# A backbone layer on eight cores: head 0's gate products run per channel block beside the modulation, splits and decays get places of their own in the order of steps, and weight units lie contiguous in device memory

## What was changed

Head 0's `f` and `b` products are taken out of the list and run per channel block (`first_gates`), placed among the modulation's products. The units of `f` and `b` of a head are one unit of 256 columns, `fb`. Tokens and the first three modulation units are loaded in turn, and most of the small tables after the last modulation unit. On ScalarE and VectorE, modulation and the parts of `hT` are ordered between the splits. All lower parts of `hT` are written by VectorE (GpSimd wrote the even blocks before), and GpSimd copies `hown` from `hT`. Splits and decays become steps of their own, with split buffers by a table (`slot_of`). A unit is one run of 8 KB per partition in device memory; the host packs it so. The same products are computed.

```diff
 def first_steps():
 
-    steps, waiting, own = [], [], iter(units_of("hq", "q", "zH", "zA", "gA", "gH"))
+    steps, own = [], iter(units_of("hq", "q", "zH", "zA", "gA", "gH"))
+    split, waiting = iter(units_of("hq", "q", "zH", "zA", "gA", "gH")), []
 
     def step(*what):
         steps.append(what)
+
+    def flush():
         while waiting:
-            steps.append(("join",) + waiting.pop())
+            step("join", *waiting.pop())
 
     def product():
+        flush()
         what = next(own)
         step("own", *what)
         waiting.append(what)
 
-    for h in range(HEADS):
+    def split_next():
+        what = next(split, None)
+        if what is not None:
+            step("split", *what)
+
+    step("split", "fb", 1)
+    split_next()
+    step("f", 0)
+    step("b", 0)
+    step("decays_f", 0)
+    split_next()
+    step("f", 1)
+    step("b", 1)
+    step("decays_f", 1)
+    split_next()
+    product()
+    split_next()
+    product()
+    step("split", "fb", 2)
+    product()
+    product()
+    flush()
+    step("decays_b", 0)
+    split_next()
+    step("split", "fb", 3)
+    for h in range(2, HEADS):
         step("f", h)
+        flush()
+        step("scan", h - 2)
+        if h == 2:
+            step("decays_b", 1)
+        else:
+            step("decays_f", h - 1)
+            step("decays_b", h - 1)
         product()
-        if h < 2:
-            product()
+        split_next()
         step("b", h)
+        flush()
         product()
-        if h == 0:
-            product()
-        if h > 0:
-            step("scan", h - 1)
+        split_next()
+        step("split", *(("fb", h + 2) if h + 2 < HEADS else ("k", h + 2 - HEADS)))
         if h == 4:
             step("qss")
         if h == 5:
             step("qrot")
+    step("scan", HEADS - 2)
+    step("decays_f", HEADS - 1)
+    step("decays_b", HEADS - 1)
...
-UNITS = list(MOD)
-for _s in STEPS:
-    if _s[0] in ("f", "b"):
-        UNITS.append(_s)
-    elif _s[0] == "own":
-        UNITS.append(_s[1:])
-    elif _s[0] == "k" and _s[1] % 3 == 0:
-        UNITS.append(("k", _s[1] // 3))
+UNITS = MOD[:4] + [("fb", 0)] + MOD[4:]
+UNITS += [_s[1:] for _s in STEPS if _s[0] == "split"]
 UNITS += units_of("gv", "i")
 UNITS += TAIL
 
...
+        RAW.append((0, 1, 2, RING, 0, 1, 2, RING, 0)[_n])
...
+def slot_of(what, u):
+
+    if what == "mod":
+        return MOD.index((what, u)) % 2
+    if what in ("fb", "k"):
+        return 0 if u % 2 else 2
+    if what == "hq":
+        return (1, 2, 0, 1)[u]
+    return 1
+
+
...
+            return a["w_fb"][u] if what in GATES else a["w_units"][PACKED.index(n)]
...
-            sp.dma_start(small[:], a["small"]).then_inc(small_in, 16)
-
-            for i in range(TILES // 2):
+            sp.dma_start(small[:, 0:SMALL_FIRST], a["small"][:, 0:SMALL_FIRST]).then_inc(small_in, 16)
+
+            def tokens_load(i):
                 sp.dma_start(xt[:, 2 * i:2 * i + 2, :],
                              a["tokens"][2 * i * P:(2 * i + 2) * P, :].rearrange("(t p) d -> p t d", p=P)
                              ).then_inc(x_in[i], 16)
+
             for n in range(len(UNITS)):
+                if n < TILES // 2:
+                    tokens_load(n)
...
-                src, w = unit_source(n)
-                sp.dma_start(wraw[RAW[n]][:, :, 0:w], src).then_inc(raw_in[RAW[n]], 16)
-                if UNITS[n] == ("f", 0):
+                sp.dma_start(wraw[RAW[n]][:].rearrange("p k c -> p (k c)"), unit_source(n)).then_inc(raw_in[RAW[n]], 16)
+                if UNITS[n] == MOD[-1]:
+                    sp.dma_start(small[:, SMALL_FIRST:], a["small"][:, SMALL_FIRST:]).then_inc(tables_in, 16)
...
+            def gate_f_block(h, k):
+
+                def toks(part):
+                    return hT[:, k, part, :].rearrange("p (a b) -> p a b", b=TC)[:, 0::2, :]
+                w = split_buffer(split_index("fb", h))
+                return mm3(ps[0].rearrange("p (a b) -> p a b", b=TC), w[:, 0, k, 0:P], w[:, 1, k, 0:P],
+                           toks(0), toks(1), k == 0, k == KB - 1)
+
+            def gate_b_block(h, k, bank, t):
+                w = split_buffer(split_index("fb", h))
+                return mm3(PS[:, bank, 0:t.stop - t.start], w[:, 0, k, P:UC], w[:, 1, k, P:UC],
+                           hT[:, k, 0, t], hT[:, k, 1, t], k == 0, k == KB - 1)
...
+            def first_gates(k):
+
+                if k == 0:
+                    lo_wait(pe, split_index("fb", 0))
+                h_wait(pe, k)
+                last = gate_f_block(0, k)
+                if k == KB - 1:
+                    last.then_inc(f_ready, 1)
+                gate_b_block(0, k, 1, slice(0, TL))
+                last = gate_b_block(0, k, 2, slice(TL, T))
+                if k == KB - 1:
+                    last.then_inc(b_ready, 1)
...
-            for t in range(4):
-                x_transposes(t)
+            x_transposes(0)
+            x_transposes(1)
             pe.wait_ge(sc_ready, 1)
-            for o, (_, u) in enumerate(MOD):
-                mod_product(u)
-                if o == 0:
-                    x_transposes(4)
-                    x_transposes(5)
-                if o > 0:
-                    mod_join(MOD[o - 1][1])
-            mod_join(MOD[-1][1])
+            mod_product(MOD[0][1])
+            mod_join(MOD[0][1])
+            x_transposes(2)
+            x_transposes(3)
+            mod_product(MOD[1][1])
+            mod_join(MOD[1][1])
+            x_transposes(4)
+            x_transposes(5)
+            mod_product(MOD[2][1])
+            mod_join(MOD[2][1])
+            mod_product(MOD[3][1])
+            first_gates(0)
+            mod_join(MOD[3][1])
+            first_gates(1)
+            mod_product(MOD[4][1])
+            mod_product(MOD[5][1])
+            mod_join(MOD[4][1])
+            first_gates(2)
+            mod_join(MOD[5][1])
+            mod_product(MOD[6][1])
+            first_gates(3)
+            mod_product(MOD[7][1])
+            mod_join(MOD[6][1])
+            first_gates(4)
+            mod_join(MOD[7][1])
+            for k in range(5, KB):
+                first_gates(k)
...
-            n_mod = len(MOD)
-            for m in range(n_mod):
-                split_hi(m)
-                if m == 3:
-                    xT_copy(4)
-                    xT_copy(5)
-                if m >= 2:
-                    prod_copy(*MOD[m - 2])
+            def mod_hi(o):
+                split_hi(split_index(*MOD[o]))
+
+            squares(0)
+            mod_hi(0)
+            squares(1)
+            prod_copy(*MOD[0])
+            mod_hi(1)
+            squares(2)
+            prod_copy(*MOD[1])
+            mod_hi(2)
+            xT_copy(4)
+            mod_hi(3)
+            xT_copy(5)
+            prod_copy(*MOD[2])
             modulate(0)
+            split_hi(split_index("fb", 0))
             modulate(1)
-            prod_copy(*MOD[-2])
+            prod_copy(*MOD[3])
+            mod_hi(4)
+            mod_hi(5)
+            prod_copy(*MOD[4])
             modulate(2)
-            prod_copy(*MOD[-1])
             modulate(3)
-            split_hi(n_mod)
-            for k in range(4, KB):
-                modulate(k)
-            for m in range(n_mod + 1, n_mod + SLOTS):
-                split_hi(m)
+            mod_hi(6)
+            prod_copy(*MOD[5])
+            mod_hi(7)
+            prod_copy(*MOD[6])
+            modulate(4)
+            modulate(5)
+            prod_copy(*MOD[7])
+            modulate(6)
+            modulate(7)
...
+            def h_parts(k):
                 dve.wait_ge(h_ready, k + 1)
-                v.tensor_copy(hown[:, k, 0, :], htmp[:, k % 4, 0:TOK])
                 v.tensor_copy(hT[:, k, 0, :], htmp[:, k % 4, :]).then_inc(h_hi, 1)
-
-            def h_lower_odd(k):
...
+            def mod_lo(o):
+                split_lo(split_index(*MOD[o]))
 
             x_diag(0)
-            x_diag(1)
+            mod_lo(0)
             xT_copy(0)
             xT_copy(1)
-            x_diag(2)
-            split_lo(0)
+            x_diag(1)
+            mod_lo(1)
             xT_copy(2)
             xT_copy(3)
-            for m in range(1, len(MOD)):
-                split_lo(m)
-                if m == 4:
-                    mod_finish(0)
+            x_diag(2)
+            mod_finish(0)
+            mod_lo(2)
+            mod_lo(3)
+            h_parts(0)
+            split_lo(split_index("fb", 0))
+            h_parts(1)
+            mod_lo(4)
             mod_finish(1)
-            h_parts(0)
-            h_parts(1)
+            mod_lo(5)
+            h_parts(2)
+            h_parts(3)
+            mod_lo(6)
+            mod_lo(7)
             mod_finish(2)
-            h_parts(2)
+            h_parts(4)
+            h_parts(5)
             mod_finish(3)
-            h_parts(3)
-            split_lo(len(MOD))
...
+            for k in range(KB):
+                pool.wait_ge(h_lo, k + 1)
```

(142 more changed lines are left out.)

85 lines of the change are left out of this document (14 added, 71 removed).

## The computation

```python
mod = jax.nn.silu(c) @ w_mod[l] + b_mod[l]
shift, scale, gate = jnp.split(mod[:, None, :], 3, axis=-1)
h = _rms(x, norm_gain[l]) * (1.0 + scale) + shift
hc = _rms(ctx, norm_gain[l]) * (1.0 + scale_c) + shift_c
f_l = _log_forget(h @ _cols(W, "hgrn_f_fwd"), lb_f)   # 8 heads x 128, also b_l, and f_c, b_c of hc
b_l = _log_forget(h @ _cols(W, "hgrn_f_bwd"), lb_b)
o_h, o_hc = _hgrn2_bidir(q_h, f_l, b_l, v_hl, q_hc, f_c, b_c, v_hc)  # products of gates over the tokens
o_a = _diff_attention(q_l, jnp.concatenate([k_c, k_l], axis=3), jnp.concatenate([v_c, v_l], axis=2), lam)
y = _merge(h, W, o_a, o_h, lam_init, subln_g, hgrn_g, w_ba, w_bh, w_o)
x = x + gate * y
```

## Where the time went without the edit

| what | before |
|---|---|
| median of 3 runs | 524.6 us (524.22 to 524.68) |
| profiled execution, its own time | 528.24 us |
| span of the slowest core (0) in the profile | 526.7 us |
| TensorE matmul busy | 478.5 us (91%), 3224 instructions |
| VectorE busy | 335.1 us (64%) |
| ScalarE busy | 239.9 us (46%) |
| DMA, hardware queue | 80656 packets, 76.05 MB, 48.3% of 16 engines |
| a unit of `w_in`, 1024 KB, from issue to landing | 6.5 us (median) |

### Its profile

How to read it: one execution, slowest core, us unless ns; L and a number is a source line. 1 busy time by engine, 2 the same in 40 slices (tenths; PEclk the granted TensorE clock), 3 DMA queues, 4 the chain that set the end, 5 groups by cost and what they waited for, 6 DMA issues and landing times.

```text
span 526.7 us, 8818 instructions; the slowest of 8 cores (520.1 to 526.7 us)
## 1 busy us (share of the span) xinstructions
PE 478.5 (91%) x3224; PEld 428.2 (81%) x3224; DVE 335.1 (64%) x488; ACT 239.9 (46%) x334; POOL 93.3 (18%) x84
## 2 busy tenths in 40 slices
PE   0797489799999999999999999998999999989777
PEld 0775369688989888989999999996888888879767
DVE  1477997577776799778485757475654212486864
ACT  2576834734425453364073544265332202557651
POOL 0200420000000000000459772324000000034230
PEclk9998689989999999999999999999999999989898
DMA  7999328845544645457505050500225052877950
GB/s 219 308 273 272 102 70 246 234 126 182 153 137 129 193 121 160 125 183 215 160 2 161 1 161 1 161 0 2 67 94 161 18 162 81 247 230 206 266 169 21
DMA packets 80697, 76.60 MB, mean 145 GB/s; under 512 B 1360, under 2 KB 79632, under 8 KB 80656
## 3 DMA queue, kind: packets, MB, share of 16 engines
q1 hardware_dynamic: 80656, 76.05, 48.3%
HBM read 75.79 MB, written 0.26 MB: 144 GB/s over the span
## 4 chain that ended last, share of the span: by engine, by line
PE 69%; DVE 10%; DMA 6%; issue 5%; ACT 4%; SPq 3%; POOL 1%; DVEq 0%; ACTq 0%; POOLq 0%
PE PS L434 14%; PE PS L435 14%; PE PS L436 14%; PE PS L447 5%; PE PS L448 5%; DMA wraw_more<-w_mod 5%; DVE wsplit L1086 3%; SPq L414 3%; PE PS L515 3%; PE PS L499 2%; ACT wsplit L808 2%; PE PS L716 2%; PE PS L579 2%; PE PS L531 2%; PE PS L578 2%
## 5 line engine op out<-in xcount | busy, mean ns | idle before, releaser
L1086 DVE TENSOR_TENSOR wsplit<-wraw,wsplit 128x2048 fp32r<-128x2048 f32 (+1 forms) x57 | 114.9, 2024 | 43.8 <-ACT wsplit L808 42.8
L808 ACT ACTIVATE wsplit<-wraw 128x2048 fp32r<-128x2048 f32 (+1 forms) x58 | 97.3, 1679 | 16.4 <-DMA wraw<-w_in 9.6
L434 PE MATMUL PS<-hT,wsplit 128*128 128x512 f32 (+1 forms) x192 | 71.3, 372 | 6.8 <-DVE wsplit L1086 6.5
L435 PE MATMUL PS<-hT,wsplit 128*128 128x512 f32 (+1 forms) x192 | 69.7, 363 | 0.0
L436 PE MATMUL PS<-hT,wsplit 128*128 128x512 f32 (+1 forms) x192 | 69.5, 362 | 0.0
L434 PE MATMUL PS<-wsplit,hT 128*128 128x256 f32 x192 | 55.3, 288 | 0.0
L436 PE MATMUL PS<-wsplit,hT 128*128 128x256 f32 x192 | 54.3, 283 | 0.0
L435 PE MATMUL PS<-wsplit,hT 128*128 128x256 f32 x192 | 54.3, 283 | 0.0
L447 PE MATMUL PS<-wsplit,hown 128*128 128x256 f32 x192 | 47.2, 285 | 3.2 <-DVE wsplit L1086 3.2
L434 PEld LDWEIGHTS PS<-hT,wsplit 128*128 128x128 f32 x192 | 37.3, 194 | 13.3 <-issue 8.2
L448 PE MATMUL PS<-wsplit,hown 128*128 128x256 f32 x192 | 46.1, 280 | 0.0
(11 more groups left out here) (253 smaller groups left out, 1045.0 us busy)
## 6 DMA issues: line engine op xcount, KB each, us to landing
wraw<-w_in SPq DMA_DIRECT2D x35, 1024.0 KB, 6.5
wraw<-w_mod SPq DMA_DIRECT2D x10, 1024.0 KB, 10.0
wraw<-w_f SPq DMA_DIRECT2D x8, 512.0 KB, 4.3
wraw<-w_b SPq DMA_DIRECT2D x8, 512.0 KB, 4.2
xt<-tokens SPq DMA_DIRECT2D x3, 1024.0 KB, 12.3
wraw<-w_br_hgrn SPq DMA_DIRECT2D x3, 1024.0 KB, 7.4
wraw<-w_br_attn SPq DMA_DIRECT2D x3, 1024.0 KB, 6.4
wraw<-w_out SPq DMA_DIRECT2D x3, 1024.0 KB, 7.4
```

The lines of the kernel that those rows point to most:

```text
L434: mm(dst, xh, yh, start=first, stop=False)
L435: mm(dst, xh, yl, start=False, stop=False)
L808: f(split_buffer(m)[:, 0, :, 0:w], wraw[RAW[n]][:, :, 0:w], ACT.Copy).then_inc(hi_ready, 1)
L1086: v.tensor_tensor(s[:, 1, :, 0:w], wraw[RAW[n]][:, :, 0:w], s[:, 0, :, 0:w].bitcast(F32), ALU.subtract).then_inc(lo_dve, 1)
```

## Timing with the edit

Run time went up by 5.3%.

The kernel after took 555.0 us (median of 5 runs, 547.9 to 556.3) against 524.6 us before: 5.3% slower, ratio 1.0532 [1.0441, 1.0623]. In each of these five runs between two and eight cores ran at a mean TensorE clock of 0.90 to 0.92 while the others held 0.95 or more, and this also befalls single runs of the kernel before.

What follows compares the result with a forecast made beforehand. Loading was taken to bound the kernel to about 48 us, VectorE and ScalarE's chain until hT at 71.9 us, then TensorE. Gains 8.8 + 10 + 3 less 1.5 and 2.5, about 18 us, gave 507 us, between 499 and 515.

Steps and rivals of the forecast that it cites:

- Small new waits in the heads: In the first heads, decays and splits together ask much of VectorE; priced at 2 to 3 us of new waits.
- The stall at 100 to 110 us goes: A stall leaving TensorE 3.1 us idle at a clock of 0.85 goes with the ordered splits, a gain of 3 us.
- Head 0's `b` products move into idle time: Head 0's b products, from 79.43 to 88.23 us, move from TensorE's full stretch into the idle one, gaining 8.8 us.
- longer waiting for head 1's split: First product after head 0 needs fb 1's split, about 4 us, some 2.5 already paid before; 1.5 us in the sum.
- `hT` finished at 61 to 62 us: Landing near 48 us, then splits, product, join and last two blocks, about 13 us; in place of 71.9, gaining 10 us.
- The layout counts for nothing: Contiguous units may land a little sooner, but the DMA engines are already full at 278 GB/s; counted as nothing.
- The way to the slower side: Head 0 blocks waiting for VectorE hold up modulation products; hT ends near 80 us, time 529 us; chance of slower 0.04.

## Review

### Why the prediction was wrong

The prediction was 507 us (499 to 515), from a sum of 18 us gained. Measured were 555.0 us, and 545.7 us in a repeat with every core at a mean clock of 0.95 or more, against 527.4 us for the kernel before in the same rounds. The main cause lies in the splits, the steps in which ScalarE and then VectorE make the two parts of a weight unit that TensorE multiplies by. From the second group of own-token units on, these units share one split buffer, so the split of the next one can be made only between two products, and the list puts VectorE's forward and backward decays (some 9.5 us of work) ahead of it. With the backward decays alone moved behind that split the kernel took 534.5 us instead of 545.7 us, and the span of a core, as a mean over cores and runs, fell from 541.2 to 529.8 us. That is 11.4 of the 18.7 us that a core had lost (522.5 before). The place of the decays is shown by that run; the share of the single buffer is argued, as no run gave these units a second one.

- **Small new waits in the heads: the step that failed.** It was priced at 2 to 3 us, for decays and splits that meet on VectorE in the first heads. In the repeated run of after, core 0's TensorE waits were 17.9 us in the two stretches from 85 to 125 and 180 to 280 us; before the change they were 3.8 us. Most of it is not in the first heads, where the wait for decays is 1.9 us, but from head 5 on, with 9.3 us for splits and 1.8 us for decays. In the normal head VectorE just fits: decays, two own splits and one gate split are about 9.5 + 3 x 2.3 = 16.4 us, in a period of some 20 us of TensorE work, but within it the split can start only after the product and has to be over before the gate product of 8 us ends. Head 5 adds a reciprocal of 3.35 us and more for the queries, and TensorE waits 3.8 us. The order before split three units ahead, in three rotating buffers, and kept TensorE at 19.9 to 20.0 of 20 us in the same stretch. The Trainium skill ("TensorE: Matmul & The Clock Gate", section "Architectural detail: the array is 16× 32×32, not 1× 128×128") calls ScalarE and VectorE strict FIFO: they take their instructions in the order in which these were queued. The trace agrees, as the split whose upper part was ready at 186.7 us started at 193.8 us, right behind the last decay.
- **The stall at 100 to 110 us goes, a gain of 3 us.** It did not go: it became larger, 6.8 us of waits between 85 and 125 us on core 0 in place of 3.1 us. The four products of the first own-token group are each followed at once by their own join (a small product that puts the copy of the result in its place), which waits for ScalarE's copy (four waits, 4.9 us; the longest has a split of 1.91 us on ScalarE ahead of the copy), and the first scan waits 1.9 us for the decays of head 0. The order of splits alone was read, and the place of the joins was passed over. With the joins behind the next product, on top of the moved decays, a core took 3.5 to 4.2 us less.
- **Head 0's `b` products move into idle time, 8.8 us.** This step held. On core 0 the lead at the start of head 1 was 9.8 us (73.6 against 83.4 us for the same work): 8.8 us for `b`, 2.7 us for the earlier `hT`, less 1.7 us of longer waiting for head 1's split, which had been priced at 1.5. The terms of that stage had summed to 17 us, and what is missing is `hT`. It matters little, though, that the blocks stand among the modulation's products. With all eight behind the modulation, `b` still beside `f`, the kernel took 534.1 us against 534.5 us, and a core 0.8 to 1.5 us more. `b` in its old place behind own-token products was not tried with the new order.
- **`hT` finished at 61 to 62 us, a gain of 10 us: this step failed too.** It was finished at 69.2 us on core 0, a gain of 2.7 us, and over the eight cores at a mean of 70.7 us against 70.8 us before, no gain. The landing was better than forecast (the last modulation unit was issued at 39.5 us and landed at 44.8 us on core 0, in place of 48 us), but 13 us from there to the end became 24 us. The list puts the splits of the last two modulation units behind blocks 2 and 3 of `hT`. VectorE idled 2.46 us for those blocks and split the last unit only at 54.5 to 56.8 us, 12 us after it had landed. Then block 4 of head 0's gates stands ahead of the last join on TensorE. The chain from landing to `hT` was summed by its own pieces, without what stands between them in the orders of VectorE and TensorE.
- **The layout counts for nothing.** With the old order it was worth 4.0 us a core (523.6 against 528.2 us): in the second of the page's 40 slices the loads moved 333 GB/s instead of 308, and over the eight cores the last modulation unit landed 3.2 us sooner. With the new order there was no such gain (545.7 with it, 544.3 without). The unit landed sooner there too, at a mean of 46.3 and 47.0 us in two profiled runs against 49.4 us with the old layout, but `hT` did not come sooner (70.7 and 72.0 against 70.9 us), as the order of VectorE's work held it back.
- **The way to the slower side** was given as TensorE held up in the modulation, with `hT` late, at a chance of 4%. The side was right, by luck, and the mechanism was not: `hT` was forecast near 80 us on that way and came at a mean of 70.7 us, and the time was lost between 90 and 280 us. What that way tells of is there at a small size: with head 0's blocks behind the modulation `hT` came 1.9 us sooner over the eight cores (70.0 against 71.9 us).

Each wait also costs what follows it. On core 0 after, the 512-column matmuls of the gates follow each other every 0.43 us right after a wait and every 0.23 us later, and the clock of the window from 110 to 120 us is 0.72. The two levels are 1.2 and 2.4 GHz; before the change the clock was 1.00 from 180 to 280 us without a break. This accounts for most of what the moved decays gave beyond the waits. On core 0 the waits in that stretch shrank by 7.1 us (from 11.1 to 4.0 us). The clocks of its five windows of 20 us were 0.85, 0.98, 1.00, 1.00 and 0.91 in the repeat and 1.00 four times and 0.91 with the decays moved, which is an estimated 3.4 us less of lost clock, 10.5 us together. Core 0 gained 8.1 us in its span, after a start of head 1 that was 2.6 us later in that run.

With the decays and the joins both moved, a core took 525.6 us, still 3.1 us more than before the change. What is left on core 0 are waits of 1.9 and 1.8 us for decays ahead of two scans and of 1.4 and 0.5 us for splits; that these make up the rest was not tried.

### What to carry to other kernels

When work is moved into an idle stretch, ask first which engine ends that stretch, and walk its order from the landing of the last load to the end: a stage finishes earlier only if that order lets it. Count the work done on both sides before two times are called a lead. When a list orders several engines, walk each engine's own queue through it: an operand must stand ahead of long work that nobody needs yet, and fewer buffers for it mean less time in which it can be made. Joins, and other steps that need a copy, go behind the next independent product.

### What the runs showed of the hardware

Beside its two levels (1.2 and 2.4 GHz, 0.50 and 1.00) TensorE's granted clock showed a third, 0.81. Core 7 of the profiled run of after against core 0 of the same run, two windows:

```profile
220.00:260.00 40.00, 38.19 (x230) 35.56 (x229) 24.33 (x31) 13.88 (x18) 0.00 (x0) 0.79 0.32 110
260.00:300.00 40.00, 38.77 (x302) 37.87 (x301) 26.07 (x45) 16.34 (x28) 19.81 (x21) 0.81 0.37 129
```

```profile
220.00:260.00 40.00, 36.96 (x255) 34.59 (x256) 26.79 (x41) 13.32 (x17) 0.00 (x0) 0.96 0.43 158
260.00:300.00 40.00, 38.11 (x312) 37.06 (x311) 25.86 (x43) 20.62 (x36) 23.74 (x25) 0.91 0.22 80
```

In that run cores 2 and 3 (from about 125 us), and 6 and 7 (from about 205 us), had it for a stretch of some 160 us, and ended 9 to 15 us after core 0; cores 0, 1, 4 and 5 never had it. Four later runs of the same kernel did not show it in any core's mean clock. Single runs of the kernel before fell to mean clocks of 0.81 to 0.93 on some cores and took 540 to 577 us. What sets it off was not found: the kernel before, with neither the new layout nor the new order, has such runs too. The chip of the first five runs is not on record, so a difference between chips is not ruled out. The Trainium skill ("TensorE: Matmul & The Clock Gate", section "Seeing it yourself") tells of a peak-current limiter with a ratio of 13/16, that is 0.81, which takes a whole die once a third core runs dense matmuls. The level agrees with this trace. The rest does not: in the profiled run it held two cores of a die and not the other two, and most of the runs on all eight cores kept every core's mean clock at 0.945 or more.
